# Forgetting attention: 4-row products behind the masks, score blocks closed one by one, maxima taken negated

## The chip, the cores and the metric

The kernel runs on one core of a Trainium2 chip. The core has a matrix engine (TensorE, PE in the rows), a vector engine (VectorE, DVE), an activation engine (ScalarE, ACT), a general engine (GpSimd, POOL) and a queue that issues the DMAs (SyncE, SP). Each runs its own list of instructions in order and waits on semaphores for the others. The metric is the device time of one execution in microseconds; less is better. The time before is 2154.9 us, the median of three runs (2152.42 to 2155.55). One more execution was profiled: 2148.99 us, of which 2146.8 us are the span of the instructions.

## The reference, cut to what matters

Two transformer blocks on 512 tokens of width 1024. Two of their attentions are touched. The first is the forgetting attention of the first block: 8 heads of width 64, causal, in 4 blocks of 128 queries, where block i sees 128(i+1) keys.

```python
for i in range(S // Q_BLOCK):
    logits = einsum("bqhd,bkhd->bhqk", qb, kb) * scale
    logits = logits + cum[:, :, q0:kl, None] - cum[:, :, None, :kl]
    mask = k_pos[None, :] <= q_pos[:, None]
    p = softmax(where(mask, logits, NEG_INF))
    outs.append(einsum("bhqk,bkhd->bqhd", p, vb))
```

The second is the latent attention of the second block, 8 heads, not causal:

```python
q = (rms_norm_2(c_q, g_q) @ w_uq)
sc = einsum(qn, k_nope) + einsum(qr, k_rope)
p = softmax(sc.astype(float32) * scale)        # scale = 192 ** -0.5
return einsum('bhqk,bkhd->bqhd', p, v)
```

Beside the forgetting attention the first block computes a depthwise causal convolution of width 31 over 512 channels, and its second half needs a memory attention over 256 tokens.

## The kernel before, in words

Each engine has a program of its own, written out in order by hand (`tensor_program`, `scalar_program`, the vector program, `pool_program`). What an engine waits for is looked up by name in a table of semaphore values. PSUM has 8 banks that are handed out in turn; a bank is given again only when its last reader has freed it.

Nearly every matrix product is three products (`mm3`): the operands are split into a high and a low part (names that end in H and L), and low x high, high x low and high x high are added up in PSUM. For each such operand ACT writes the high part and DVE (or POOL, for most weights) the low part, a `TENSOR_TENSOR` that subtracts the high part from the value (`low`).

The forgetting attention goes head by head. Between the steps of the heads, PE computes the tiles of the q and k projection (`qk_tile`, 24 products of 512 columns each), up to head 3. For head h+1 the engines do this:

- PE, `fox_s`: for the 4 blocks the mask (`MKR`, 4 products of 128x128), then the scores (`KH,QL`, `KL,QH`, `KH,QH`; 64 rows; 12 products over 128 to 512 columns), then the cumulated log gates (`KA,QA`, 4 rows, 4 products). Blocks 0 and 1 lie in one bank, blocks 2 and 3 in one each. The last of these products, which adds the gates, closes a block, so the four close close to each other.
- DVE, `fox_max`: the row maxima of the blocks (`TENSOR_REDUCE SM<-ps`, from PSUM), and after blocks 1, 2 and 3 a `TENSOR_SCALAR SM<-SM` of one or two columns that negates them in SBUF, each behind a wait for DVE's own last write.
- ACT, `fox_exp`: exp with the negated maximum as bias and the row sum as a second output. DVE, `fox_rcp`: one reciprocal for the head. ACT, `fox_norm`: the four blocks are scaled.
- PE, `fox_t`: 10 transposes (`IDT,PP`). ACT and DVE split the result (`PTH`, `PTL`). PE, `fox_pv`: 12 products.

DVE also carries the convolution: 124 taps of 512 columns (`SCALAR_TENSOR_TENSOR ps<-U,PAR,ps`), which `convolve(n, ...)` places n at a time into its program: 7, 6 and 3 of them behind the first three q and k tiles (`qk_out`), then 3 between the maxima and the reciprocal of each head and 7 behind the reciprocal, until they run out in head 5. The bank that the masks of a head are written to is free only when DVE has scaled an earlier q or k tile out of it (`TMP<-ps,TMP`). When the taps are done, POOL adds up the four convolution tiles, behind the squares of the memory (`MSQ`), and PE takes their column sums.

The latent attention has the same steps (`mla_s`, `mla_max`, `mla_exp`, `mla_t`, `mla_pv`) with four score blocks of 512 columns, each in its own bank and closed by itself. Its maxima are multiplied by -scale in SBUF (`TENSOR_SCALAR SM<-SM`, one per block), and exp takes the scale.

## Time and profile before

| | |
|---|---|
| median of 3 runs | 2154.9 us |
| profiled execution | 2148.99 us, span 2146.8 us |
| PE busy | 2058.1 us, 96% of the span |
| DVE busy | 1304.2 us, 61% |
| ACT busy | 838.1 us, 39% |
| POOL busy | 937.4 us, 44% |
| chain that ended last | PE 81%, DVE 12%, ACT 4% |
| granted TensorE clock, mean | 0.986 of full speed |

A busy share is over the whole span; what counts for this change is the stretch from 195 to 320 us, the forgetting attention, and that from 884 to 1003 us, the latent one.

Three views are used below. In the table by stretches the columns are: the stretch in us, its length, the busy time of PE, of PE's weight loads, of DVE, ACT and POOL, each with its number of instructions, then the granted TensorE clock (1.00 is full speed), the DMA share and GB/s. In the timeline they are: start, duration, engine, line, operation, output and inputs, shapes, count, and in brackets the engine's idle time before it with what ended it. In the view of a source line: engine and operation, count, duration in ns (least, median, most), first and last start, shapes.

### The profile page before, as it was taken

How to read it: one execution, taken by the hardware profiler on the slowest of the kernel's cores; microseconds unless marked ns; L12 is line 12 of the kernel's file. 1: busy time of each engine (PE TensorE's matmuls, PEld its weight loads, DVE VectorE, ACT ScalarE, POOL GpSimd, SP SyncE). 2: the span in 40 equal slices, each digit the busy share in tenths (PEclk: the TensorE clock that was granted, in tenths of full speed). 3: DMA queues.
4: the chain of work that ended last, by engine and by line, in shares of the span. 5: the costliest groups of instructions: out<-in, count | busy, mean ns of one | idle time of the engine just before them, and what ended most of it. 6: DMA issues, size and time to landing. Idle time of an engine off the chain costs nothing.

```text
span 2146.8 us, 23762 instructions
## 1 busy us (share of the span) xinstructions
PE 2058.1 (96%) x9763; PEld 1696.1 (79%) x9763; DVE 1304.2 (61%) x1650; ACT 838.1 (39%) x1207; POOL 937.4 (44%) x403
## 2 busy tenths in 40 slices
PE   7999989899999999999999999999998899999997
PEld 5777768778888887787888888888887788888886
DVE  7767861753235444564477776445669757777644
ACT  4633574651122224676343333223322234333322
POOL 4253146563444445212444444444667544444343
PEclk9999889999999999999999999999999999999999
DMA  6322112212222221111222222224222312222221
GB/s 202 145 105 79 40 40 103 75 59 98 98 93 86 97 98 67 42 42 60 79 79 98 98 98 87 93 76 167 99 89 98 113 65 81 96 98 98 98 98 40
DMA packets 34416, 191.96 MB, mean 89 GB/s; under 512 B 3887, under 2 KB 4479, under 8 KB 14916
## 3 DMA queue, kind: packets, MB, share of 16 engines
q1 hardware_dynamic: 34308, 190.44, 25.4%
q8 instruction: 77, 1.26, 0.2%
q14 instruction: 31, 0.25, 0.0%
HBM read 176.72 MB, written 13.64 MB: 89 GB/s over the span
## 4 chain that ended last, share of the span: by engine, by line
PE 81%; DVE 12%; ACT 4%; POOL 2%; issue 1%; DMA 0%; ACTq 0%; SPq 0%; DVEq 0%; POOLq 0%
PE ps L138 76%; PE ps L137 4%; DVE ps L173 2%; DVE X L161 1%; DVE X L173 1%; DVE VG L161 1%; DVE TMP L161 1%; PE ps L146 1%; ACT PA L152 1%; ACT PA L155 1%; DVE SM L182 1%; DVE PAL L161 0%; DVE VG L173 0%; POOL WL L161 0%; POOL X L161 0%
## 5 line engine op out<-in xcount | busy, mean ns | idle before, releaser
L161 POOL TENSOR_TENSOR WL<-W,WH 128x2048 fp32r<-128x2048 f32 (+3 forms) x157 | 663.6, 4229 | 955.6 <-ACT WH L154 952.2
L138 PE MATMUL ps<-HH,WL 128*128 128x512 f32 (+1 forms) x1408 | 546.3, 388 | 18.1 <-DVE HL L173 7.9
L138 PE MATMUL ps<-HL,WH 128*128 128x512 f32 (+1 forms) x1408 | 539.3, 383 | 0.0
L138 PE MATMUL ps<-HH,WH 128*128 128x512 f32 (+1 forms) x1408 | 539.0, 383 | 0.0
L154 ACT ACTIVATE WH<-W 128x2048 fp32r<-128x2048 f32 (+2 forms) x148 | 275.1, 1859 | 327.1 <-PE ps L138 327.1
L138 PEld LDWEIGHTS ps<-HH,WL 128*128 128x128 f32 x1408 | 265.6, 189 | 79.1 <-DVE HL L173 12.0
L138 PEld LDWEIGHTS ps<-HH,WH 128*128 128x128 f32 x1408 | 265.5, 189 | 51.9
L138 PEld LDWEIGHTS ps<-HL,WH 128*128 128x128 f32 x1408 | 265.7, 189 | 50.7 <-issue 0.2
L161 DVE TENSOR_TENSOR MRL<-MID,MRH 128x512 fp32r<-128x512 f32 x76 | 177.5, 2366 | 162.4 <-ACT MRH L154 162.4
L138 PE MATMUL ps<-MRH,WL 128*128 128x512 f32 x608 | 238.2, 392 | 3.3 <-ACT PAD L154 2.2
L138 PE MATMUL ps<-MRH,WH 128*128 128x512 f32 x608 | 236.7, 389 | 0.0
L138 PE MATMUL ps<-MRL,WH 128*128 128x512 f32 x608 | 236.6, 389 | 0.0
L161 DVE TENSOR_TENSOR MID<-TMP,TMP 128x512 f32<-128x512 f32 x44 | 175.8, 3995 | 30.7 <-ACT TMP L155 30.7
L154 ACT ACTIVATE PAD<-ps 128x512 f32<-128x512 f32 x88 | 52.7, 601 | 273.0 <-PE ps L138 273.0
L173 DVE SCALAR_TENSOR_TENSOR TMP<-PAD,PAR,TMP 128x512 f32<-128x512 f32 x176 | 140.8, 800 | 6.2
L138 PEld LDWEIGHTS ps<-MRH,WL 128*128 128x128 f32 x608 | 114.1, 188 | 28.6 <-ACT PAD L154 3.0
L138 PEld LDWEIGHTS ps<-MRH,WH 128*128 128x128 f32 x608 | 114.1, 188 | 23.9
L138 PEld LDWEIGHTS ps<-MRL,WH 128*128 128x128 f32 x608 | 114.1, 188 | 23.8 <-issue 0.5
L161 POOL TENSOR_TENSOR TMP<-TMP,TMP 128x512 f32<-128x512 f32 x47 | 62.3, 1325 | 85.0 <-ACT TMP L155 83.3
L161 DVE TENSOR_TENSOR TMP<-ps,TMP 128x512 f32<-128x512 f32 x36 | 24.9, 690 | 113.8 <-PE ps L138 105.6
L173 DVE SCALAR_TENSOR_TENSOR X<-X,ps 128x512 f32<-128x512 f32 (+1 forms) x36 | 22.6, 629 | 113.7 <-PE ps L138 113.6
L167 DVE TENSOR_SCALAR TMP<-PAD,PAR 128x512 f32<-128x512 f32 x88 | 42.3, 480 | 72.3 <-ACT PAD L154 72.3
(357 smaller groups left out, 3308.9 us busy)
## 6 DMA issues: line engine op xcount, KB each, us to landing
W<-in_up SPq DMA_DIRECT2D x44, 1024.0 KB, 4.8
W<-in_down SPq DMA_DIRECT2D x22, 1024.0 KB, 4.8
W<-in_w_up SPq DMA_DIRECT2D x16, 1024.0 KB, 4.8
W<-in_w_down SPq DMA_DIRECT2D x16, 1024.0 KB, 4.8
W<-in_hy_in SPq DMA_DIRECT2D x12, 1024.0 KB, 4.7
kd<-STG SPq DMA_DIRECT2D x36, 256.0 KB, 2.0
KB<-kd SPq DMA_DIRECT2D x8, 1024.0 KB, 5.9
W<-in_win_ag SPq DMA_DIRECT2D x4, 1024.0 KB, 4.9
```

Of the source, the lines that this page charges most:

```text
L137: return self.eng.matmul(out, lhs, rhs, start=start, stop=stop, skip_group_check=True)
L138: return self.eng.matmul(out, lhs, rhs, start=start, stop=stop)
L146: return QUIET if self.eng is None else self.eng.transpose(out, src, ident)
L152: return self.eng.activation(out, src, fn, bias=bias, scale=scale, accum_out=total)
L154: return self.eng.activation(out, src, fn, scale=scale)
L155: return self.eng.activation(out, src, fn, scale=scale, bias=bias)
L161: return QUIET if self.eng is None else self.eng.tensor_tensor(out, a, b, op)
L167: return self.eng.tensor_scalar(out, a, s1, None, o1)
L173: return self.eng.scalar_tensor_tensor(out=out, in0=a, scalar=s, in1=b, op0=o1, op1=o2)
L182: return QUIET if self.eng is None else self.eng.reduce_max(out, src, AX)
```

## The change

- In `fox_s` the four 4-row products stand right behind the masks, ahead of the 64-row products. A block is now closed by its last score product (block 0 with block 1), not by the gates.
- The maxima of both attentions are taken with the reduction's negate flag. The 3 `TENSOR_SCALAR` of each forgetting head and the 4 of each latent head are gone, 24 + 32 = 56, with DVE's waits for itself between reduction and negation.
- So that the latent scores need no factor at exp, the factor 192^-0.5 goes into the root of q's norm: the root is taken of 192 times the mean square plus 192 eps, with a new parameter column.
- Of the 16 taps behind the first three q and k tiles, 7, 6, 3 becomes 8, 8, 0: three taps go from between the third tile and head 0's maxima to ahead of that tile. No later tap moves.

```diff
+         ("eps6q", 1)]
...
+            return self.eng.reduce_max(out, src, AX, negate=True)
...
                     pe.mm(logits(h, i)[:, nk - 128:nk], IDR[:], MKR[:], i != 1, False, True)
+                for q in range(4):
+                    pe.wait_ge(*at("aug", q, g))
+                for i in range(4):
+                    pe.mm(logits(h, i), QA[ab:ab + 4, g, blk(i)], KA[ab:ab + 4, g, 0:128 * (i + 1)], False, False, True)
                 pe.wait_ge(*at("q", j))
                 pe.wait_ge(*at("k", j))
                 for i in range(4):
                     nk = 128 * (i + 1)
-                    pe.mm3(logits(h, i), QH[hd, j, blk(i)], QL[hd, j, blk(i)], KH[hd, j, 0:nk], KL[hd, j, 0:nk],
-                           False, False, True)
-                for q in range(4):
-                    pe.wait_ge(*at("aug", q, g))
-                for i in range(4):
-                    ins = pe.mm(logits(h, i), QA[ab:ab + 4, g, blk(i)], KA[ab:ab + 4, g, 0:128 * (i + 1)], False, True,
-                                True)
+                    ins = pe.mm3(logits(h, i), QH[hd, j, blk(i)], QL[hd, j, blk(i)], KH[hd, j, 0:nk], KL[hd, j, 0:nk],
+                                 False, True, True)
                     if i:
                         ins.then_inc(*up(acc, ("fs", h, i)))
...
-                        root(("cqs",), 8, "eps6")
+                        root(("cqs",), 8, "eps6q", scale=MLA_DIM)
...
-                    expo(("ls", h, i), PA[:, i, :], 512, MLA_SCALE, 32 * (h % 2) + 160, *need)
+                    expo(("ls", h, i), PA[:, i, :], 512, 1.0, 32 * (h % 2) + 160, *need)
...
-                if n < 3:
-                    convolve((7, 6, 3)[n], 3)
+                if n < 2:
+                    convolve((8, 8)[n], 3)
...
-                    dve.rmax(SM[:, s + i:s + i + 1], logits(h, i)).then_inc(*out())
-                    if i:
-                        mx = SM[:, s + (0 if i == 1 else i):s + i + 1]
-                        dve.wait_ge(*now(dve_tile))
-                        dve.ts(mx, mx, -1.0, None, ALU.mult).then_inc(
-                            *out(("max", "fs", h, i), *[("max", "fs", h, 0)] * (i == 1)))
+                    dve.rmax(SM[:, s + i:s + i + 1], logits(h, i), True).then_inc(
+                        *out(*[("max", "fs", h, i)] * (i > 0), *[("max", "fs", h, 0)] * (i == 1)))
...
-                    dve.rmax(mx, bank("ls", h, i)[:]).then_inc(*out())
-                    dve.wait_ge(*now(dve_tile))
-                    dve.ts(mx, mx, MLA_SCALE, -1.0, ALU.mult, ALU.mult).then_inc(*out(("max", "ls", h, i)))
+                    dve.rmax(mx, bank("ls", h, i)[:], True).then_inc(*out(("max", "ls", h, i)))
```

On PE, one head of `fox_s` before, from its masks (`MKR`) to its gate products (`KA,QA`), with three of the twelve score products:

```order
L137 MATMUL ps<-MKR,IDR 128x128 x4
L137 MATMUL ps<-KH,QL 128x128
L137 MATMUL ps<-KL,QH 128x128
L137 MATMUL ps<-KH,QH 128x128
...
L137 MATMUL ps<-KH,QH 128x512
L137 MATMUL ps<-KA,QA 128x128
L137 MATMUL ps<-KA,QA 128x256
L137 MATMUL ps<-KA,QA 128x384
L137 MATMUL ps<-KA,QA 128x512
```

and the same head now:

```order
L138 MATMUL ps<-MKR,IDR 128x128 x4
L138 MATMUL ps<-KA,QA 128x128
L138 MATMUL ps<-KA,QA 128x256
L138 MATMUL ps<-KA,QA 128x384
L138 MATMUL ps<-KA,QA 128x512
L138 MATMUL ps<-KH,QL 128x128
L138 MATMUL ps<-KL,QH 128x128
L138 MATMUL ps<-KH,QH 128x128
```

The gate products moved across the twelve score products; the number of products and of changes between 128, 64 and 4 rows is the same.

On DVE, head 0 before: the third q and k tile (`TMP_79`), its low part, the taps, the maxima (`TENSOR_REDUCE`) and their negations, the reciprocal:

```order
L168 TENSOR_SCALAR ps<-U,PAR 128x512
L173 SCALAR_TENSOR_TENSOR ps<-U,PAR,ps 128x512 x3
L173 SCALAR_TENSOR_TENSOR TMP_79<-ps,TMP_81 128x512
L161 TENSOR_TENSOR QL<-TMP_79,QH 128x512
L173 SCALAR_TENSOR_TENSOR ps<-U,PAR,ps 128x512 x3
L182 TENSOR_REDUCE SM<-ps 128x1 x2
L167 TENSOR_SCALAR SM<-SM 128x2
L182 TENSOR_REDUCE SM<-ps 128x1
L167 TENSOR_SCALAR SM<-SM 128x1
L182 TENSOR_REDUCE SM<-ps 128x1
L167 TENSOR_SCALAR SM<-SM 128x1
L179 RECIPROCAL SM<-SM 128x4
```

and now:

```order
L169 TENSOR_SCALAR ps<-U,PAR 128x512
L174 SCALAR_TENSOR_TENSOR ps<-U,PAR,ps 128x512 x6
L174 SCALAR_TENSOR_TENSOR TMP_79<-ps,TMP_81 128x512
L162 TENSOR_TENSOR QL<-TMP_79,QH 128x512
L186 TENSOR_REDUCE SM<-ps 128x1 x4
L180 RECIPROCAL SM<-SM 128x4
```

The three taps stand ahead of the third tile, and the four reductions follow each other with nothing between them, here and in the later heads.

## Rows read from the trace of the kernel before

**Rows 1.** Table by stretches, forgetting attention; the clock stands ahead of DMA share.

```profile
208.00:221.60 13.60, 13.53 (x44) 11.35 (x45) 8.71 (x19) 6.43 (x18) 0.00 (x0) 0.50 0.00 1
221.60:242.10 20.50, 18.87 (x105) 15.85 (x104) 17.43 (x32) 10.04 (x22) 4.58 (x1) 1.00 0.16 52
242.10:249.00 6.90, 6.90 (x22) 5.32 (x21) 4.98 (x14) 2.89 (x10) 0.00 (x0) 0.51 0.00 0
...
276.30:303.60 27.30, 23.20 (x106) 19.22 (x105) 14.80 (x32) 20.70 (x43) 15.57 (x10) 0.75 0.00 1
```

**Rows 2.** Timeline of PE: idle times in the forgetting attention (start, duration, ..., idle before).

```profile
206.55 0.73 PE L146 MATMUL ps<-IDT,PP 128*128 128x128 f32 x2 [1.02 <-ACT PP L155]
...
240.87 0.63 PE L137 MATMUL ps<-MKR,IDR 128*128 128x128 f32 x4 [1.63 <-DVE TMP L173]
...
272.34 0.63 PE L137 MATMUL ps<-MKR,IDR 128*128 128x128 f32 x4 [0.90 <-DVE TMP L173]
279.81 0.73 PE L146 MATMUL ps<-IDT,PP 128*128 128x128 f32 x2 [0.54 <-ACT PP L155]
...
292.28 1.13 PE L138 MATMUL ps<-TMP,ONE 128*128 128x512 f32 x2 [2.81 <-POOL TMP L161]
```

**Rows 3.** Timeline of DVE, head 0: third tile, its low part, first maxima.

```profile
198.51 0.68 DVE L173 SCALAR_TENSOR_TENSOR TMP<-ps,TMP 128x512 f32<-128x512 f32 x1
199.89 1.01 DVE L161 TENSOR_TENSOR QL<-TMP,QH 128x512 fp32r<-128x512 f32 x1 [0.70 <-ACT QH L154]
...
202.79 0.61 DVE L182 TENSOR_REDUCE SM<-ps 128x1 f32<-128x128 f32 x2
```

**Rows 4.** Timeline of ACT, head 0's first exp and head 1's scaling.

```profile
203.64 0.37 ACT L152 ACTIVATE PP<-ps,SM 128x128 f32<-128x128 f32 x1 [2.48 <-DVE SM L167]
...
219.50 1.92 ACT L155 ACTIVATE PP<-PP,SM 128x128 f32<-128x128 f32 x4 [1.28 <-DVE SM L179]
```

**Rows 5.** Timeline of POOL: low parts of weights in the forgetting attention.

```profile
195.75 4.60 POOL L161 TENSOR_TENSOR WL<-W,WH 128x2048 fp32r<-128x2048 f32 x1 [8.31 <-ACT WH L154]
223.79 4.58 POOL L161 TENSOR_TENSOR WL<-W,WH 128x2048 fp32r<-128x2048 f32 x1 [23.44 <-ACT WH L154]
254.12 4.59 POOL L161 TENSOR_TENSOR WL<-W,WH 128x2048 fp32r<-128x2048 f32 x1 [25.75 <-ACT WH L154]
...
300.04 4.56 POOL L161 TENSOR_TENSOR WL<-W,WH 128x2048 fp32r<-128x2048 f32 x1 [0.48 <-ACT WH L154]
```

**Rows 6.** Timeline of ACT: a table load with work right behind it.

```profile
315.94 1.28 ACT L155 ACT_TABLE_LOAD   x1
317.23 0.82 ACT L155 ACTIVATE CO<-CO,PAR 128x512 f32<-128x512 f32 x1
```

**Rows 7.** Timeline of DVE: low part of a q tile, then head 2's maxima.

```profile
227.54 1.38 DVE L161 TENSOR_TENSOR QL<-TMP,QH 128x512 fp32r<-128x512 f32 x1 [0.70 <-ACT QH L154]
...
230.38 0.61 DVE L182 TENSOR_REDUCE SM<-ps 128x1 f32<-128x128 f32 x2
...
231.09 0.55 DVE L182 TENSOR_REDUCE SM<-ps 128x1 f32<-128x384 f32 x1
...
232.54 2.06 DVE L173 SCALAR_TENSOR_TENSOR ps<-U,PAR,ps 128x512 f32<-128x512 f32 x3
```

**Rows 8.** Timeline of PE: the gate products of head 1.

```profile
214.32 1.53 PE L137 MATMUL ps<-KA,QA 4*128 4x128 f32 x4
```

**Rows 9.** Timeline of DVE: heads 4, 5 and 7.

```profile
256.46 2.80 DVE L161 TENSOR_TENSOR QL<-TMP,QH 128x512 fp32r<-128x512 f32 x1 [0.70 <-ACT QH L154]
...
275.53 0.62 DVE L182 TENSOR_REDUCE SM<-ps 128x1 f32<-128x128 f32 x2 [0.40 <-PE ps L137]
...
302.67 1.96 DVE L167 TENSOR_SCALAR SM<-SM 128x2 f32<-128x2 f32 x1
```

**Rows 10.** Timeline of ACT: head 7's first exp.

```profile
304.66 0.37 ACT L152 ACTIVATE PP<-ps,SM 128x128 f32<-128x128 f32 x1 [0.44 <-DVE SM L167]
```

**Rows 11.** View of line 168: the negations of the latent attention.

```profile
L168 DVE TENSOR_SCALAR SM<-SM x32: 153/154/157, 887.1 to 996.8; 128x1 f32<-128x1 f32 x32
```

More of the change, by code:

```diff
@@ L26 @@
 MEM_SCALE = float(128.0 ** -0.5)
-MLA_SCALE = float(192.0 ** -0.5)
+MLA_DIM = 192.0
 ROOT_D = 1.0 / 32
@@ L37 @@
          ("ln1_g1", 8), ("ln1_b1", 8), ("ln2_g1", 8), ("ln2_b1", 8), ("b_forget", 8),
-         ("inv", 1), ("sgn", 1), ("one", 1), ("eps6", 1), ("eps5", 1), ("halfpi", 1)]
+         ("inv", 1), ("sgn", 1), ("one", 1), ("eps6", 1), ("eps5", 1), ("halfpi", 1),
+         ("eps6q", 1)]
 POFF, _at = {}, 0
@@ L179, in recip, with rmax @@
         return QUIET if self.eng is None else self.eng.reciprocal(out, src)
-    def rmax(self, out, src):
-        return QUIET if self.eng is None else self.eng.reduce_max(out, src, AX)
+    def rmax(self, out, src, negate=False):
+        if self.eng is None:
+            return QUIET
+        if negate:
+            return self.eng.reduce_max(out, src, AX, negate=True)
+        return self.eng.reduce_max(out, src, AX)
     def fill(self, out, v):
@@ L1315, in scalar_program, with root @@
                             wp_high(1, 1, 1)
-            def root(sums, slot, eps, nb=4):
+            def root(sums, slot, eps, nb=4, scale=1.0):
                 act.wait_ge(*at(*sums))
-                act.act(SM[:, slot:slot + nb], sums_of(nb, *sums), ACT.Sqrt, 1.0, par(eps)).then_inc(
+                act.act(SM[:, slot:slot + nb], sums_of(nb, *sums), ACT.Sqrt, scale, par(eps)).then_inc(
                     *out(("root", *sums), ("free", *sums)))
@@ L3231, in layout @@
     p[:, POFF["eps6"]] = 1e-6
+    p[:, POFF["eps6q"]] = 192e-6
     p[:, POFF["eps5"]] = 1e-5
```

## The prediction

> **What bounds the kernel now.** I read the page's busy times first: PE is busy for 96% of the span, so time can be won only where PE waits or runs at a lower clock. Of the idle times in PE's timeline those near the change are few and all lie in the forgetting attention [rows 2]: 1.02 us before head 0's transposes and 0.54 us before head 5's (both wait for ACT's scaled scores), 1.63 us before head 3's masks and 0.90 us before head 5's (DVE has not yet scaled a q or k tile out of the bank), 2.81 us for POOL's sum of the convolution. The table by stretches gives the second cost: PE's clock is at 0.50 (1.2 GHz, not 2.4) from 208.0 to 221.6 us, again from 242.1 to 249.0, and for half of 276.3 to 303.6 [rows 1]. From 208.0 to 221.6 PE is busy all the time and gets 44 products done in 13.6 us; in the next 20.5 us, at 1.00, it gets 105. The clock fell behind the wait at 206.55 and behind the one at 240.87, and returned when the dense products of the q and k tiles ran.
>
> At full clock DVE is the bound of heads 1 to 4: it is busy for 17.43 of 20.50 us there, and its tile is what the masks wait for [rows 1, 2]. In head 0, 5 and 7 it is the chain maxima, exp, reciprocal, scaling.
>
> **The change part by part.** Durations are of the profiled execution, 2148.99 us, whose span is 2146.8.
>
> *Negations, per head.* In head 2 the reductions start at 230.38 and the taps behind them at 232.54, 2.16 us later [rows 7]. The first two reductions take 0.61; the third starts at 231.09, 0.10 after their end, while instructions of DVE with nothing between them overlap by 0.07 (three taps of 0.74 take 2.06 in rows 7). So each negation costs DVE 0.17 to 0.18, three of them 0.53 us a head, and four in a latent head 0.7.
>
> *Head 0.* The three taps move ahead of the third tile. DVE's sum is the same, so by itself the move brings nothing: tile at 198.51 + 3 x 0.66 = 200.48, ACT's high part 0.7 later, low part at 201.86 instead of 199.89 [rows 3]. But the low part took 1.01 us before, since POOL's product ran until 195.75 + 4.60 = 200.35 [rows 5]; elsewhere such an instruction takes 0.69. POOL's moves by one tap, to 201.0, and is over by 201.86. So the maxima start at 201.86 + 0.61 = 202.47 instead of 202.79, and the first exp could start 0.65 later, without a negation, at 203.15. What is late next is ACT's table load, which now stands behind the later tile: high part from 201.20 to 201.83, load of 1.28 us [rows 6], 203.15 as well. Before it started at 203.64 [rows 4]: 0.5 us. Bounds: 0.15 (the negation alone) and 0.5. I take 0.5.
>
> On the table load the trace shows an ACTIVATE at 317.23 that starts 0.03 us behind a load of 1.28 [rows 6]. The Trainium skill (ScalarE: Activation LUTs, What ACT_TABLE_LOAD costs) speaks against the move: a switch costs about 2.66 us, since a drain of 1.38 comes with the load. By that rule exp would start at 204.5, 0.9 later than before, not 0.5 sooner; the trace disagrees, and the sum goes by the rows.
>
> *Blocks closed one by one.* Before, all four blocks close within the gate products, and DVE has 2.16 us of maxima behind the first of them. Now blocks 0 and 1 close six score products ahead of the end, block 2 three ahead; where DVE is free it is through with them when block 3 closes and has one reduction of 0.68 left. In head 1 the gate products end at 214.32 + 1.53 = 215.85 [rows 8] and DVE was through at 217.4; now 0.7 behind the end, some 1.0 sooner. On PE the move costs nothing that I can see: the same products, and three changes of row count a head as before. Each of those costs about 0.1 us now; what gates behind masks cost is not in the trace, so I keep 0.1 us a head either way, 0.8 in all, for the range.
>
> *Heads 1 and 2, to the masks at 240.87.* PE's share is head 0's 0.5 us. Head 2's negations: 0.53. And the low part at 227.54, which took 1.38, since POOL's product ran until 223.79 + 4.58 = 228.37 [rows 5, 7]. That product stands behind head 1's scaling on ACT, which waited for DVE's reciprocal until 219.50 [rows 4]. The reciprocal comes about 1.7 sooner (1.0 from the blocks and negations, the rest since PE is early at half clock), so POOL ends at 226.6, ahead of the low part at 227.1: 0.69 instead of 1.38. Sum at the masks 0.5 + 0.53 + 0.69 = 1.7; 1.2 of them come out of the idle time of 1.63, so PE is not yet the bound.
>
> *Heads 3 and 4, to the masks at 272.34.* The low part at 256.46 took 2.80 [rows 9], until 259.26, again 0.55 behind POOL's end at 254.12 + 4.59 = 258.71 [rows 5]; POOL's start follows head 3's reciprocal, which comes 0.9 sooner against PE. 0.9 + 0.53 = 1.4. This uses up the idle time of 0.90 and a short wait ahead of it, for `PTL`; little is left.
>
> *Head 5.* The reductions waited 0.40 for the gates [rows 9]; now they don't. With the negations the reciprocal, the scaling and the last transposes come 0.4 + 0.53 + 0.1 = 1.05 sooner. ACT's squares for the memory stand behind this scaling, POOL's sums behind them, and PE's wait of 2.81 ends with those: the same 1.05 arrives there.
>
> *Head 7.* The negation at 302.67 took 1.96 [rows 9]: it reads and writes SBUF and stood until POOL's product ended at 300.04 + 4.56 = 304.60 [rows 5]. The reductions, which read PSUM, never stood like that. Without it exp waits for its table load only, which ended 0.44 ahead of it [rows 10]: 0.42.
>
> *Latent attention.* 32 negations of 0.154 [rows 11]. PE waits for this chain in head 0 alone; in the others it has other products, so their 0.7 of DVE time each is hidden by PE's work. 0.18 us. The factor in the root costs nothing: the same instructions with other constants.
>
> Sum at unchanged clock: 0.5 + 1.2 + 1.4 + 1.05 + 0.42 + 0.18 = 4.75, 4.8 us. If the POOL terms (0.69 and 0.9) and most of head 0 don't come, 2.9 are left.
>
> *The clock.* Shorter waits and closed gaps make PE denser where it fell. What a stretch costs: half its length, as far as PE is the bound. The first is worth at most 6.8 us, of which 5.6 arrive until DVE binds; the second 3.4. The late ones mostly cover waits. I take 1.0 us, because the waits at 206.55 and 240.87 become shorter but don't vanish. Together 5.8 us: the profiled execution would be at 2143.2. The median of the runs shown is 5.9 above the profiled one, and I take the difference over to it: 2154.9 - 5.8 = 2149.1.
>
> **The rivals.**
>
> 1. *Hidden.* Only the waits that end directly in the chain give: 2.9 us, 2152.0. For it: the contended low parts depend on where POOL happens to be, and the tap move is no gain by itself. Against it: the same 0.55 behind POOL's end in all three low parts.
> 2. *The clock stays up behind head 0.* Then 4.8 + 5.6 = 10.4 us, 2144.5. For it: the wait at 206.55 halves. Against it: the three shorter waits for ACT's scaling behind it stay.
> 3. *The clock falls more often; slower.* Now transposes, masks and gate products, all short or thin, follow each other ahead of the 64-row products. If that lets the clock fall in heads 1 and 2, which run at full clock from 221.6 on, for as long as after head 0, each costs 6.8 us: -4.8 + 13.6 = +8.8, 2163.7. It decides from 9.1 us of added PE time, that is 18 us more at half clock. Against it: what is thin is of the same length as before, only the order differs.
> 4. *The table load is on the chain with a drain.* Head 0 loses 0.9 instead of winning 0.5: 5.8 - 1.4 = 4.4, 2150.5. This is what the skill's rule would give; rows 6 speak against it.
>
> **How the numbers follow.** A measurement of this kernel can tell about 0.2%, 4.3 us, from no change. Forecast 0.45, hidden 0.24, clock stays up 0.20, falls more often 0.06, table load 0.05. The forecast is faster with 0.38 and no change with 0.07; hidden is no change with 0.22; clock stays up is faster; the table load is 0.03 and 0.02; the slower case holds 0.06 and spread of the runs 0.01. Faster 0.63, same 0.30, slower 0.07. The range reaches from beyond the second rival, 2142, to above the first plus PE's 0.8 us and 2 us of spread between runs, 2155.5.
>
> **What would show it.** Right: DVE has no `TENSOR_SCALAR SM<-SM` in either attention; head 0's exp starts about 203.15, right behind its table load; the low parts at about 225 and 255 take 0.7 and under 2.8; PE's idle time before head 3's masks falls from 1.63 to about 0.5, and that before head 5's nearly vanishes; head 7's exp follows its load; the latent attention is as long as before within 0.3 us. Wrong: PE's time from 195 to 320 us shrinks by less than 3 us though its clock is unchanged, or the products with `KA,QA` and the ones behind them stand further apart than before. If the time at 0.50 is much more or less than the 34 us of rows 1 (13.6, 6.8 and half of 27.3), the clock decides and not my steps.

## The result

The kernel with the change takes 2138.26 us, the median of four runs (2136.92 to 2141.72). The kernel before, measured beside it, takes 2153.66 us (four runs, 2149.94 to 2155.55). The ratio is 0.9934, with a 95% interval of 0.9914 to 0.9954: faster by 14.2 us by the ratio (the two medians are 15.4 apart) where 5.8 were forecast. The sign was right, the size was not, and the time lies outside the range that was given. In a later comparison the same kernel gave 0.9933 [0.9921, 0.9945].

The profiled executions differ by less: 2148.99 us before, 2138.58 after, and their spans by 10.0 (2146.8 and 2136.8). Over the 60 runs of the kernel before that the experiments below were compared with (one of 4112.8 us left out, as is one of 5230.28 us of `g1_fill_before`) the mean is 2150.8 us and 13 were quicker than its profiled execution; that of the kernel after is like its other runs. The traces therefore explain 10 of the 14.2 us; what is known of the rest stands with the carry-over to the median, below.

### The profile after, against the rows of before

The table by stretches, first of the kernel before, for its forgetting attention (from the first mask to the first product with `HM`) in three sections: to the masks of 240.87, to those of 272.34, to the end; the fourth line is its latent attention. Columns as in [rows 1].

```profile
196.37:240.87 44.50, 41.31 (x188) 33.50 (x186) 34.09 (x66) 21.29 (x50) 8.56 (x2) 0.85 0.14 48
240.87:272.34 31.47, 30.26 (x133) 24.84 (x133) 27.61 (x48) 15.02 (x36) 4.59 (x1) 0.78 0.12 38
272.34:310.77 38.43, 31.59 (x152) 25.65 (x153) 22.75 (x50) 29.03 (x64) 17.44 (x12) 0.82 0.13 52
...
884.42:1002.01 117.59, 113.27 (x590) 93.84 (x591) 74.23 (x146) 88.24 (x172) 17.27 (x7) 1.00 0.14 47
```

The same four stretches of the kernel after:

```profile
196.67:235.72 39.05, 37.05 (x187) 29.81 (x186) 33.90 (x57) 20.77 (x50) 9.15 (x2) 0.96 0.15 55
235.72:264.21 28.49, 27.28 (x133) 22.64 (x133) 25.78 (x42) 14.90 (x36) 4.59 (x1) 0.88 0.15 47
264.21:302.27 38.06, 33.33 (x153) 27.17 (x153) 19.54 (x41) 29.05 (x64) 17.42 (x12) 0.73 0.13 49
...
877.51:993.27 115.76, 112.23 (x590) 94.00 (x591) 69.83 (x114) 86.48 (x172) 17.29 (x7) 1.00 0.14 47
```

The sections became shorter by 5.45, 2.98 and 0.37 us, together 8.8, and the latent attention by 1.83. The rest of the span adds up to +0.6: it holds half-clock stretches of its own, which differ between the two executions. To read a section, take PE's busy time off its length. What is left is PE's idle time: 3.19, 1.21 and 6.84 us before, 2.00, 1.21 and 4.73 after, so 3.3 us less. The other 5.5 are busy time, and PE computes the same products; the clock is the difference. It was at 0.50 for 13.7 + 13.7 + 13.6 = 41.0 us of the three sections before and for 3.4 + 6.8 + 20.5 = 30.7 us now. Half of those 10.3 us is 5.15. (The prediction counted 34 us before; 6.8 us from 259.2 on stand in none of its rows.)

The largest piece is the stretch behind head 0, first row of [rows 1]: there 44 products in 13.6 us at 0.50. Of the kernel after, the same microseconds, and then its first stretch at half clock:

```profile
208.00:221.60 13.60, 13.56 (x79) 11.34 (x78) 12.04 (x22) 8.77 (x20) 2.36 (x1) 1.00 0.01 1
225.30:228.70 3.40, 3.40 (x13) 3.12 (x13) 3.40 (x8) 2.15 (x8) 0.00 (x0) 0.50 0.71 289
```

79 products instead of 44: the clock stayed at 1.00, and DVE, at 8.71 us of work there before, is now at 12.04 of 13.6. PE's idle times in its timeline, the answer to [rows 2]:

```profile
206.29 0.73 PE L147 MATMUL ps<-IDT,PP 128*128 128x128 f32 x2 [0.44 <-ACT PP L156]
...
225.01 0.59 PE L138 MATMUL ps<-PTH,VL 128*128 128x512 f32 x1 [0.61 <-DVE PTL L162]
235.72 0.63 PE L138 MATMUL ps<-MKR,IDR 128*128 128x128 f32 x4 [0.39 <-DVE TMP L174]
264.21 0.63 PE L138 MATMUL ps<-MKR,IDR 128*128 128x128 f32 x4 [1.21 <-DVE TMP L174]
...
284.19 1.12 PE L139 MATMUL ps<-TMP,ONE 128*128 128x512 f32 x2 [1.30 <-POOL TMP L162]
...
291.59 2.00 PE L138 MATMUL ps<-ONE,CO 128*128 128x96 f32 x8 [1.40 <-POOL CO L162]
```

The waits of 1.02, 1.63 and 2.81 us are down to 0.44, 0.39 and 1.30, and the one of 0.54 in head 5 is gone. But 1.40 us have come up at the next products that take a result of POOL (291.59), where PE didn't wait before: for POOL's sums it waits 2.70 us in all, 2.81 before. (A wait of 1.30 for DVE in head 7, at 306.20, stood in no row of the prediction; it is 0.59 now, for ACT, at 299.07.) The wait ahead of head 5's masks has grown from 0.90 to 1.21: PE arrives there 8.1 us earlier, and DVE's tile is what it waits for.

ACT and DVE in head 0, the answer to [rows 3] and [rows 4]:

```profile
202.15 1.28 ACT L153 ACT_TABLE_LOAD   x1
203.44 0.37 ACT L153 ACTIVATE PP<-ps,SM 128x128 f32<-128x128 f32 x1
```

```profile
202.16 0.69 DVE L162 TENSOR_TENSOR QL<-TMP,QH 128x512 fp32r<-128x512 f32 x1 [0.70 <-ACT QH L155]
202.77 1.67 DVE L186 TENSOR_REDUCE SM<-ps 128x1 f32<-128x128 f32 x4
```

This execution starts head 0's masks 0.30 later (196.67). With that taken off, exp starts at 203.14, the forecast 203.15, and 0.01 us behind its load. The low part took 0.69 instead of 1.01. The four reductions take 1.67; from the first reduction to the instruction behind the last negation it was 2.16 [rows 7].

The low parts near 225 and 255 on DVE, now 221.39 and 249.78, and POOL's products beside them (the answer to [rows 5] and [rows 7]):

```profile
221.39 2.96 DVE L162 TENSOR_TENSOR QL<-TMP,QH 128x512 fp32r<-128x512 f32 x1 [0.70 <-ACT QH L155]
...
249.78 1.93 DVE L162 TENSOR_TENSOR QL<-TMP,QH 128x512 fp32r<-128x512 f32 x1 [0.70 <-ACT QH L155]
```

```profile
219.24 4.57 POOL L162 TENSOR_TENSOR WL<-W,WH 128x2048 fp32r<-128x2048 f32 x1 [17.95 <-ACT WH L155]
246.57 4.59 POOL L162 TENSOR_TENSOR WL<-W,WH 128x2048 fp32r<-128x2048 f32 x1 [22.76 <-ACT WH L155]
```

The first didn't get free of POOL. It got deeper into it: 2.96 us, until 224.35, again 0.54 behind POOL's end at 223.81. The second is shorter by 0.87. In the second profile of the kernel after (`f0_after`) the two take 1.65 and 1.74, so how deep they get varies between executions of one program.

### The profile page after: what moved, and what is told of

Read it like the earlier page. It is cut to its first block, busy times and chain, and to the rows that moved or that the text cites. A ratio compares the mean times of both kernels' runs of the same rounds, so it can differ in the third digit from the quotient of the medians.

```text
span 2136.8 us, 23706 instructions
## 1 busy us (share of the span) xinstructions
PE 2052.0 (96%) x9763; PEld 1693.0 (79%) x9763; DVE 1294.2 (61%) x1594; ACT 835.9 (39%) x1207; POOL 937.1 (44%) x403
## 4 chain that ended last, share of the span: by engine, by line
PE 81%; DVE 10%; ACT 4%; POOL 3%; issue 1%; DMA 0%; ACTq 0%; SPq 0%; DVEq 0%; POOLq 0%
PE ps L139 76%; PE ps L138 4%; DVE ps L174 2%; DVE X L162 1%; DVE X L174 1%; POOL X L162 1%; DVE VG L162 1%; DVE TMP L162 1%; PE ps L147 1%; POOL WL L162 1%; DVE VG L174 0%; DVE Y L162 0%; POOL TMP L162 0%; DVE HYL L162 0%; ACT PM L153 0%
## 5 line engine op out<-in xcount | busy, mean ns | idle before, releaser
L162 DVE TENSOR_TENSOR MID<-TMP,TMP 128x512 f32<-128x512 f32 x44 | 175.7, 3994 | 30.7 <-ACT TMP L156 30.7
```

The lines of the kernel that those rows point to most:

```text
L162: return QUIET if self.eng is None else self.eng.tensor_tensor(out, a, b, op)
```

## The experiments

All ratios are against the kernel before on the same chip, with five rounds where nothing else is said. "Stage" is the forgetting attention as above: 114.40 us before, 105.60 after, each from one profile; "half" is the time at 0.50 inside it, 41.0 us before and 30.7 after.

### Each part alone, put into the kernel before

Negations of the forgetting attention alone:

```diff
-                    dve.rmax(SM[:, s + i:s + i + 1], logits(h, i)).then_inc(*out())
-                    if i:
-                        mx = SM[:, s + (0 if i == 1 else i):s + i + 1]
-                        dve.wait_ge(*now(dve_tile))
-                        dve.ts(mx, mx, -1.0, None, ALU.mult).then_inc(
-                            *out(("max", "fs", h, i), *[("max", "fs", h, 0)] * (i == 1)))
+                    dve.rmax(SM[:, s + i:s + i + 1], logits(h, i), True).then_inc(
+                        *out(*[("max", "fs", h, i)] * (i > 0), *[("max", "fs", h, 0)] * (i == 1)))
```

> Before with the maxima of the forgetting attention negated by the reduction, nothing else changed (PE order, taps and latent attention as before). Theory A (the gain over my 4.8 us is the clock, which falls less behind head 0 once the chain there is shorter): about 3.5 us from 24 negations and the two low parts that no longer meet POOL, and part of the clock gain on top, 5 to 9 us in all, with less time at half clock between 195 and 305 us. Theory B (the products' order is what keeps the clock up): 2 to 3.5 us and the stretch of some 13 us at half clock behind head 0 stays.

Measured: 2146.09 us, ratio 0.9976 [0.9965, 0.9987]; stage 110.12, half 27.4. It is the largest single part, and in its profile the 13.7 us behind head 0 are gone too, though its transposes still waited 0.75 us for ACT.

The order on PE alone:

```diff
+                for i in range(4):
+                    pe.mm(logits(h, i), QA[ab:ab + 4, g, blk(i)], KA[ab:ab + 4, g, 0:128 * (i + 1)], False, False, True)
...
-                    ins = pe.mm(logits(h, i), QA[ab:ab + 4, g, blk(i)], KA[ab:ab + 4, g, 0:128 * (i + 1)], False, True,
-                                True)
+                    ins = pe.mm3(logits(h, i), QH[hd, j, blk(i)], QL[hd, j, blk(i)], KH[hd, j, 0:nk], KL[hd, j, 0:nk],
+                                 False, True, True)
```

> Before with the 4-row products behind the masks and the blocks closed by their score products, nothing else. Theory A: the last maximum comes about 0.9 us sooner in heads where DVE waits for PE (1, 3, 5), 1 to 3 us in all. Theory B: 6 to 10 us, nearly the whole gain, and the long stretch at half clock behind head 0 gone or cut by a quarter.

Measured: 2147.18 us, 0.9984 [0.9972, 0.9995]; stage 113.65, half 44.4. A gain of 1.1 to 6 us by the interval. The profile shows only 0.75 of stage, with 3.4 us more at half clock than before.

The taps alone:

```diff
-                if n < 3:
-                    convolve((7, 6, 3)[n], 3)
+                if n < 2:
+                    convolve((8, 8)[n], 3)
```

> Before with 8, 8, 0 taps instead of 7, 6, 3, nothing else. Both theories: head 0's exp starts at 203.3 instead of 203.6 us, since the low part of the third tile no longer meets POOL; 0 to 1 us in time. A third theory (the taps decide whether the clock stays up behind head 0): 4 us or more.

Measured: 2151.44 us, 0.9997 [0.9987, 1.0007]; stage 115.86, half 47.8. Nothing by itself in time, though head 0's exp comes 6.96 us behind the first mask instead of 7.27, as expected. The profile matters for the clock. Its head 0 transposes wait 0.71 us, no more than in the profile with the negations alone, and here a long stretch at half clock follows:

```profile
211.00 0.73 PE L146 MATMUL ps<-IDT,PP 128*128 128x128 f32 x2 [0.71 <-ACT PP L155]
```

```profile
213.70:223.90 10.20, 10.20 (x33) 8.30 (x33) 6.81 (x17) 3.77 (x13) 0.00 (x0) 0.50 0.01 2
```

The latent part alone:

```diff
-                        root(("cqs",), 8, "eps6")
+                        root(("cqs",), 8, "eps6q", scale=MLA_DIM)
...
-                    dve.ts(mx, mx, MLA_SCALE, -1.0, ALU.mult, ALU.mult).then_inc(*out(("max", "ls", h, i)))
+                    dve.rmax(mx, bank("ls", h, i)[:], True).then_inc(*out(("max", "ls", h, i)))
```

> Before with the latent maxima negated and the factor in the root, nothing else. 0.2 us, no change that can be measured; the stretch from 884 to 1003 us is shorter by 0.1 to 0.4 us. If the latent part had a share in the gain, over 2 us.

Measured: 2149.33 us, 0.9995 [0.9986, 1.0004]; the latent attention takes 115.75 us instead of 117.59, and between 115.70 and 115.81 in every profile with the edit, 117.54 to 117.60 in every one without. That attention is shorter by 1.84 in this profile; the whole time is too spread to tell that from nothing.

The forgetting attention of this run is that of the kernel before, unchanged, so it shows how much one program varies: 113.33 us, half 44.5. Here the clock was at 0.50 for 3.4 us already ahead of head 0's transposes (209.48), PE came too late to wait there, and behind them it stayed at 1.00:

```profile
202.90:206.30 3.40, 3.40 (x10) 2.63 (x9) 3.37 (x8) 0.93 (x2) 0.00 (x0) 0.50 0.70 226
206.30:226.80 20.50, 18.95 (x105) 15.66 (x104) 15.75 (x31) 14.04 (x34) 3.66 (x1) 1.00 0.04 15
```

So the place of a stretch in one profile proves little. The sum over the stage is steadier: 41.0 and 44.5 us in the two profiles of the old program, 30.7 and 27.7 in the two of the new.

### Each part taken out of the whole

The whole, once more, beside them:

> The changed kernel itself, beside the three below. The four parts alone gave ratios of 0.9976, 0.9984, 0.9997 and 0.9995; if they only add up, 0.9952, some 10 us. If they need each other (theory A: the clock stays up only when the chain of head 0 is short enough), more than that: 0.9934 as in its first measurement, 14 us.

Measured: 2138.24 us, 0.9933 [0.9921, 0.9945]; stage 104.60, half 27.7.

The whole with the negations back:

```diff
-                    dve.rmax(SM[:, s + i:s + i + 1], logits(h, i), True).then_inc(
-                        *out(*[("max", "fs", h, i)] * (i > 0), *[("max", "fs", h, 0)] * (i == 1)))
+                    dve.rmax(SM[:, s + i:s + i + 1], logits(h, i)).then_inc(*out())
...
+                        dve.ts(mx, mx, -1.0, None, ALU.mult).then_inc(
```

> The changed kernel with the three negations of each forgetting head put back in SBUF. If the parts add up: 5.2 us slower than the changed kernel (ratio to before 0.9976). If the negations' room on DVE is what lets the other parts through: only 2 to 4 us are left against before. Head 7's exp waits for a negation behind POOL's product again, and the low parts of q tiles may meet POOL.

Measured: 2146.24 us, 0.9965 [0.9953, 0.9977]; stage 112.38, half 41.0.

The whole with the old order on PE (the second diff reversed):

```diff
-                    pe.mm(logits(h, i), QA[ab:ab + 4, g, blk(i)], KA[ab:ab + 4, g, 0:128 * (i + 1)], False, False, True)
...
+                    ins = pe.mm(logits(h, i), QA[ab:ab + 4, g, blk(i)], KA[ab:ab + 4, g, 0:128 * (i + 1)], False, True,
+                                True)
```

> The changed kernel with the 4-row products behind the score products, as before. If the parts add up: 3.4 us slower than the changed kernel. If the order matters for the clock (less half-clock time because the 64-row and not the 4-row products border on the dense ones): half-clock time in the forgetting attention rises by 5 us or more and the time by more than 5.

Measured: 2139.33 us, 0.9941 [0.9929, 0.9952]; stage 107.70, half 27.6. The old order brings no more half clock, so nothing in it speaks for the order as what keeps the clock up.

The whole with the taps 7, 6, 3:

```diff
-                if n < 2:
-                    convolve((8, 8)[n], 3)
+                if n < 3:
+                    convolve((7, 6, 3)[n], 3)
```

> The changed kernel with 7, 6, 3 taps. Adding up: within 1 us of the changed kernel. Head 0's exp at 203.4 instead of 203.1 us against its masks' start. If the table load carried a drain, as the rule of rival 4 has it, this kernel would be 1 us faster than the changed one.

Measured: 2139.91 us, 0.9945 [0.9932, 0.9958]; stage 106.94, half 27.3. Exp starts 0.28 us later against the first mask, and the time isn't shorter by 1 us, as it would have been with a drain behind the table load.

Within the whole the negations are worth 0.0032, the taps 0.0012, the order 0.0008; only the first is clear of its interval. The stages agree in the order of size: 112.38, 106.94 to 107.70, and 104.60 to 105.60 for the whole. The four parts alone add up to 0.0048 of 0.0067, 0.0019 short, which is about one and a half standard errors: they may help each other, but that isn't shown.

### The clock alone

Five products that nobody needs (their bank is written again right after) go ahead of head 0's transposes in the kernel before. They fill PE's wait of 1.02 us and change nothing else:

```diff
+                    if h == 0 and j == 0:
+                        for _ in range(5):
+                            pe.mm(ps[:], IDR[:], HH[:, 0, :], True, True, shared=True)
```

> Before with five products of 512 columns ahead of head 0's transposes, into the bank that the transposes then fill, so that PE works through its wait of 1.02 us; their results are overwritten. Theory A (the clock behind head 0 costs what the change wins beyond its direct terms): the long stretch at half clock behind head 0 goes or shrinks in most executions, 2 to 6 us faster. Theory B' (DVE is the bound of heads 1 to 4, and the clock there costs little): within 1.5 us of before.

Measured: 2148.78 us, 0.9987 [0.9975, 0.9999]; stage 111.48, half 30.7. Its timeline of PE:

```profile
205.72 1.29 PE L137 MATMUL ps<-HH,IDR 128*128 128x512 f32 x5
206.88 0.73 PE L146 MATMUL ps<-IDT,PP 128*128 128x128 f32 x2
...
222.59 0.63 PE L137 MATMUL ps<-MKR,IDR 128*128 128x128 f32 x4 [1.20 <-DVE TMP L173]
...
251.48 0.64 PE L137 MATMUL ps<-MKR,IDR 128*128 128x128 f32 x4 [1.19 <-DVE TMP L173]
268.05 0.63 PE L137 MATMUL ps<-MKR,IDR 128*128 128x128 f32 x4 [1.32 <-DVE TMP L173]
...
288.76 2.07 PE L138 MATMUL ps<-TMP,ONE 128*128 128x512 f32 x2 [4.08 <-POOL TMP L161]
```

and the stretch behind head 0 by the table:

```profile
208.00:221.70 13.70, 13.10 (x74) 10.80 (x73) 11.48 (x23) 8.55 (x19) 0.72 (x1) 1.00 0.00 1
225.70:232.50 6.80, 6.43 (x20) 5.14 (x19) 6.70 (x17) 2.82 (x10) 0.00 (x0) 0.50 0.45 155
```

With the wait filled, the clock stays up behind head 0, and PE gets 74 products done where it got 44. Then it stands 1.20 us for DVE's tile at the masks of head 2, again 1.19 and 1.32 at later masks, and 4.08 for POOL's sum, 2.81 before. So 10.3 us less at half clock bring only 2.9 us of stage: DVE and POOL are late next. The runs say the same as the one profile: their mean granted clock is 0.9873 (eleven runs) against 0.9847 for the kernel before beside them (17 runs), and the ratio gives 2.8 us. This is the kernel before with nearly the clock of the kernel after, which makes it the right thing to compare the edits with, below.

Three such products in the kernel after, where the wait is 0.44:

```diff
+                        for _ in range(3):
+                            pe.mm(ps[:], IDR[:], HH[:, 0, :], True, True, shared=True)
```

> The changed kernel with three such products ahead of head 0's transposes. Theory A: little is left to win there, 0 to 1.5 us. If the clock behind head 0 still falls in many executions of the changed kernel: 2 us or more.

Measured: 2139.58 us, 0.9947 [0.9932, 0.9961]; stage 109.12, half 44.4. No gain, and this profile has more time at half clock, 24 us of it in one piece from 276.4. Filling a wait in one place didn't hold the clock up in the next. Against the kernel before with its fill products, in the same comparison, the edits are worth 0.9987 less 0.9947, 8.6 us.

### Taps inside the waits for ACT

In the kernel after DVE stands 0.70 us for ACT's high part at a q or k tile's low part. Here it does a tap there instead (two at the fourth tile), one more between head 0's maxima and its reciprocal, 6 and 7 behind the first two tiles, and 5, 5, 5 and 6 instead of 7 behind the reciprocals:

```diff
+                convolve(2 if n == 3 else 1, 3)
...
-                    convolve((8, 8)[n], 3)
+                    convolve((6, 7)[n], 3)
...
+            convolve(1, 3)
...
-                convolve(7, 3)
+                convolve(5 if h < 3 else 6 if h == 3 else 7, 3)
```

> The changed kernel with taps placed where DVE waits for ACT: one between each q or k tile and its low part (a wait of 0.70 us, a tap is 0.66), two in the fourth, one ahead of head 0's reciprocal; so many fewer behind the reciprocals (5, 5, 5, 6 instead of 7). If DVE is the bound of heads 1 to 4, as I hold: head 0's exp starts 1.3 us sooner, the waits ahead of the masks of heads 3 and 5 go, 2 to 5 us faster than the changed kernel. If it is not: within 1 us.

Measured: 2135.84 us (2135.21 to 2140.41, six runs), 0.9934 [0.9918, 0.9950]; stage 104.20, half 24.3. The median is the lowest of the study, the ratio that of the change itself: it can't be told from it. The profile says where the gain went. Head 0's exp starts 4.80 us behind the first mask instead of 6.77, 1.97 sooner where 1.3 were expected, and the wait ahead of head 3's masks is gone. But DVE now meets POOL's products earlier and for longer, 3.83 and 3.32 us for the two low parts that take 0.69 alone, and the wait ahead of head 5's masks is 2.31:

```profile
219.11 3.83 DVE L162 TENSOR_TENSOR QL<-TMP,QH 128x512 fp32r<-128x512 f32 x1
```

The stage is 1.4 and 0.4 us shorter than in the two profiles of the kernel after, with 6.4 and 3.4 us less at half clock, so nothing is left for the taps that these profiles could show.

### The negation in head 7 alone put back into the kernel after

```diff
+                    if h < 7:
...
+                        continue
+                    dve.rmax(SM[:, s + i:s + i + 1], logits(h, i)).then_inc(*out())
...
+                        dve.ts(mx, mx, -1.0, None, ALU.mult).then_inc(
```

> The changed kernel with the three negations back in head 7 only. If a negation in SBUF stands until POOL's product ends: the one behind block 1 takes 1 us or more and ends with POOL's product to 0.05 us, while the reductions from PSUM keep their 0.28 to 0.68. If not: it takes 0.17.

One run: 2138.52 us. Its timeline of POOL, DVE and ACT:

```profile
291.95 4.54 POOL L162 TENSOR_TENSOR WL<-W,WH 128x2048 fp32r<-128x2048 f32 x1 [0.49 <-ACT WH L155]
```

```profile
293.93 0.61 DVE L187 TENSOR_REDUCE SM<-ps 128x1 f32<-128x128 f32 x2
294.58 1.94 DVE L168 TENSOR_SCALAR SM<-SM 128x2 f32<-128x2 f32 x1
296.43 0.55 DVE L187 TENSOR_REDUCE SM<-ps 128x1 f32<-128x384 f32 x1
```

```profile
294.94 1.28 ACT L153 ACT_TABLE_LOAD   x1
296.55 0.37 ACT L153 ACTIVATE PP<-ps,SM 128x128 f32<-128x128 f32 x1 [0.33 <-DVE SM L168]
```

The negation of two numbers per row takes 1.94 us and ends at 296.52, 0.03 behind POOL's product (296.49). Exp waits 0.33 for it. The kernel after has, in the same place:

```profile
294.93 1.28 ACT L153 ACT_TABLE_LOAD   x1
296.22 0.37 ACT L153 ACTIVATE PP<-ps,SM 128x128 f32<-128x128 f32 x1
```

Exp starts 0.33 earlier, right behind its load, and from head 7's masks to the first product with `HM` it is 15.69 us instead of 16.08 at the same half-clock time. That is the forecast's 0.42 (0.39, and 0.44 in [rows 10]), and shows that the cost was the meeting with POOL, not the instruction's own 0.15. The kernel before has a second such negation, in head 6: 0.98 us at 286.40, until 0.02 behind POOL's `MSQ` product. The prediction has no term for it.

## Why the prediction came out too small

Beside each other, for the profiled executions (span 10.0 us shorter), with the kernel before with the five fill products as the step between:

| | forecast | measured |
|---|---|---|
| clock alone, in the stage | 1.0 | 2.9 (114.40 to 111.48) |
| edits, to the masks of 240.87 | 1.7 | 2.3 (41.32 to 39.05) |
| edits, to the masks of 272.34 | 1.4 | 1.5 (30.01 to 28.49) |
| edits, to the end of the stage | 1.5 | 2.1 (40.15 to 38.06) |
| latent attention | 0.2 | 1.8 (117.59 to 115.76) |
| sum | 5.8 | 10.6 |

The middle lines compare executions that both have 30.7 us at half clock in the stage, though not in the same places: the first section has 6.8 of them with the fill products and 3.4 after, the last 17.0 and 20.5. Each line is from single profiles; the second profile of the kernel after has a stage of 104.60 at 27.7, and the second of the old program (`e4_latent`) has 113.33 at 44.5. A few tenths in each line mean nothing.

**The step on the clock failed.** It said "I take 1.0 us, because the waits at 206.55 and 240.87 become shorter but don't vanish". The clock alone brings 2.9 us in the stage and 2.8 by the runs with the fill products. The wait at 206.55 didn't vanish (0.44 is left), and still no more than 3.4 us at half clock stand behind head 0 in either profile of the kernel after: what the second rival said, at a chance of 0.20. I had reasoned that a shorter wait is a weaker cause of the stretch behind it. The profiles don't bear out such a link from one wait to one stretch: behind head 0 came 13.7 us at half clock after a wait of 1.02, 10.2 after 0.98 (`e2_order`) and 0.71 (`e3_taps`), 6.8 after 0.68 (`f1_whole_but_neg`), and none after 0.75 (`e1_neg`) and 0.72 (`f3_whole_but_taps`); by "behind head 0" I mean up to the masks of head 2. What makes it fall in one execution and not in the next stays open. What holds is that the whole change and the fill products both leave less half clock over the stage. Rival 2's price, 10.4 us for both together, was near the 10.6 of the table. Part of that is luck: it took 5.6 for the clock alone, and the fill products show 2.9 in a kernel whose DVE still carries the negations. I read this as the two working on each other, since the fill products' gain ends in waits for DVE and the edits relieve DVE; then the split depends on which is counted first. No run holds the clock of before with the edits, so that isn't shown. By idle and busy time the stage has 3.3 us less of the first and 5.5 less of the second.

**The latent term was mis-sized.** "PE waits for this chain in head 0 alone; in the others it has other products" is wrong for the last head, which has no next head's products behind it. PE before, with its idle time, and DVE's last maxima:

```profile
998.81 0.33 PE L146 MATMUL ps<-IDT,PA 128*128 128x128 f32 x1 [0.78 <-ACT PA L155]
```

```profile
995.32 0.68 DVE L182 TENSOR_REDUCE SM<-ps 128x1 f32<-128x512 f32 x1
996.04 0.15 DVE L168 TENSOR_SCALAR SM<-SM 128x1 f32<-128x1 f32 x1
996.11 0.68 DVE L182 TENSOR_REDUCE SM<-ps 128x1 f32<-128x512 f32 x1
996.82 0.15 DVE L168 TENSOR_SCALAR SM<-SM 128x1 f32<-128x1 f32 x1
997.82 0.18 DVE L179 RECIPROCAL SM<-SM 128x4 f32<-128x4 f32 x1 [0.85 <-ACT PA L152]
```

and after:

```profile
989.83 0.39 PE L139 MATMUL ps<-PAH,V2H 128*128 128x512 f32 x1
990.07 0.33 PE L147 MATMUL ps<-IDT,PA 128*128 128x128 f32 x1
```

```profile
985.54 2.68 DVE L186 TENSOR_REDUCE SM<-ps 128x1 f32<-128x512 f32 x4
989.08 0.18 DVE L180 RECIPROCAL SM<-SM 128x4 f32<-128x4 f32 x1 [0.85 <-ACT PA L153]
```

Before, a reduction and its negation came every 0.79 us (996.11 less 995.32); four reductions now take 2.68, 0.67 each. The wait ahead of the last transposes is gone. Against the products around it this is worth 0.95 us; 0.19 more come in head 0, as forecast (0.18), 0.1 in head 2 and about 0.3 to 0.4 at each of the products with `CVH` at 941.21 and 972.37, where PE's waits don't show as idle time; 0.35 is lost again at 979.09, where a wait for DVE's `QR` is 1.62 instead of 1.28. For the two at `CVH` the trace doesn't name what was late, and it stays open. The rest is in steps of under 0.1.

**The steps in the forgetting attention.**

- *Negations:* right. No `TENSOR_SCALAR SM<-SM` is left in either attention. They are the part that brings most, 0.0024 of the ratio alone and 0.0032 within the whole, with the clock that comes along (0.9870 in the mean of `e1_neg`'s runs, 0.9853 beside it).
- *Head 0:* right. 0.56 us against the first mask at a forecast of 0.5, exp at the forecast time. Rival 4, the drain with the table load, is out: 0.01 us lie between load and exp, and without the tap move the kernel didn't get faster. The Trainium skill (ScalarE: Activation LUTs, What ACT_TABLE_LOAD costs) has about 2.66 us with its drain; this trace has 1.28 in both cases.
- *Low part at 227.54:* the step failed. It was to take 0.69 and took 2.96. DVE and POOL both start earlier, and I had moved POOL by 1.7 only; it moved by 4.6 (223.79 to 219.24) and DVE by 6.2 (227.54 to 221.39). The clock alone does that: with the fill products the low part takes 2.97. POOL's product stands in DVE's way for 3.5 us altogether in the two low parts (2.27 and 1.24 above 0.69), 2.8 before, head 0's 0.32 is gone. Why the first section still gained 2.3 at equal clock, where 1.7 were forecast with this term, isn't shown; between two single profiles the 0.6 may be nothing.
- *Heads 3 and 4:* the size is right at equal clock, the reason only in part: the low part is 0.87 shorter (1.93 for 2.80) as said, but the idle time before head 5's masks didn't vanish. It is 1.21.
- *Head 5:* right in part. The reductions no longer wait and start 0.48 us sooner behind the masks, but in this profile the clock is at half from 266.2 on, DVE waits 0.72 for the last block, and the reciprocal comes 6.84 us behind the masks, 6.81 before. POOL's sum then reaches PE 19.98 us behind the masks, 19.94 before: that wait is shorter because PE came later, not because POOL came sooner. Against the fill products, where the clock falls in the same place, the reciprocal and the sum come 0.73 sooner (7.57 and 20.71), 1.05 forecast.
- *Blocks closed one by one:* right. In head 1 the last maximum ends 0.73 us behind the last of PE's products for the scores; with the fill products, which keep the old order and have the same clock there, it is 1.69. The forecast said 0.7, some 1.0 sooner. That counts the negations with it.
- *Order on PE:* as forecast it costs nothing. The two changes of row count inside a head take 0.53 us from start to start before (0.205 and 0.323) and 0.52 now (0.204 and 0.318). It helps by 0.0016 alone, which its interval just parts from nothing, and by 0.0008 within the whole, which isn't parted.
- *Rival 1* (hidden) and *rival 3* (the clock falls more often) are out: the kernel takes 14 us less than rival 1's 2152.0, and the time at half clock in the stage fell instead of rising.

**The carry-over to the median failed.** I added the 5.9 us by which the median lay above the profiled execution to both kernels alike. The profiled executions were forecast at 2143.2 and measured at 2138.58, 4.6 off; the medians at 2149.1 and 2138.26, 10.8 off. The other 6.2 are this step: the kernel after has its median 0.3 us below its profiled execution. With the 10.6 us of the table in place of my 5.8 it would have given 2144.3, inside the range and still 6 us too much.

What stands behind it is known in part. The kernel before has a mean granted clock of 0.985 over its 60 runs and 0.986 in its profile; the one after 0.988 over nine runs, and 0.988 in its profile. Over the 60 runs of before, those at 0.983 average 2151.9 us (14 runs) and those at 0.987 average 2147.6 (7 runs), about 1.1 us for each 0.001. By that the 0.003 between the kernels are 3.2 us of the 12.4 between their means, and at most 6.4, if all of it arrived. Where the two were run beside each other (`f0_after` and its 11 runs of before) the clocks are 0.9882 and 0.9839; those 0.0043 would be some 4.6 of the 14.2 us. A second thing varies that these clocks don't hold: PE's first products go at half their later rate (0.43 us from start to start where it is 0.23 later) until 30.4 to 31.3 us in ten of the 14 profiles, but until 35.6 to 41.8 in `e1_neg`, `e3_taps`, `e4_latent` and `f1_whole_but_neg`, which start the stage 2.4 to 5.1 us late (in `e3_taps` another 3.4 us at half clock, from 138.6, are a part of it). How often the kernels before and after do that isn't known. How much of the remainder beyond the traces' 10 us is clock, opening or other spread stays open.

## What to carry to other kernels

Where a trace shows a long stretch at half clock behind a short wait on the matrix engine, give "it stays up" and "it doesn't" as two cases with a price each, and don't take a value in between. Price the first by what the other engines let through: here 10.3 us less at half clock brought 2.9 and not 5.15. Where a stretch lies in one profile is partly chance, so add the half-clock time up over a stage, and over more than one profile. Fill the wait with useless products once, in the kernel before. That measures the clock alone and shows who is late next, here DVE, and the other edits are then compared at equal clock. When PE hides a chain in seven heads of eight, look at the last one, and take small instructions off the engine that hands on the result: here 24 of 0.15 us each were the largest part, and one that touched SBUF beside a long POOL product took 1.94 and cost PE 0.39. Don't carry the distance between a profiled execution and the median of one kernel over to another: here it was 5.9 and then -0.3.

## What the runs showed of the hardware

- A `TENSOR_SCALAR` on one or two columns in SBUF takes 0.15 to 0.17 us by itself, and 1.94 to 1.97 where it met POOL's 4.5 us product 2.6 us into it; it ends 0.02 to 0.03 us behind POOL, in every profile that has such a meeting. `TENSOR_REDUCE` from PSUM beside the same product takes its usual 0.61 for two. A low part that meets it ends 0.54 or 0.55 behind POOL's end, in all five cases of the two traces.
- The granted clock fell to 0.50 (1.2 GHz) behind the wait of 1.02 us at 206.55 and stayed there 13.7 us while PE was busy all the time. In other profiles it fell in this place after 0.98, 0.71 and 0.68 us and didn't after 0.75 and 0.72, nor with the wait filled. Executions differ: 24.3 to 47.8 us at half clock in the stage over the 14 profiles. Yet the profile with the negations of head 7 has its stretches within 0.3 us of those of the kernel after.
- The negate flag of the reduction is free: four reductions over 128 to 512 columns take 1.67 us with it. Before, two took 0.61, the third 0.55 [rows 7] and the fourth 0.68, less 0.07 of overlap at each of two seams: 1.70.
